# Hoisting the S5 skip term out of the token loop and moving the state update to GpSimd

## The edit

The skip term `d * h` is put into `X[kc]` for all tokens of a chunk ahead of its token loop, and a tile only adds `PY` to it. The six operations of 128x4 that form the carried state go from VectorE to GpSimd (`ttp` is `tt` on GpSimd), and the two large GpSimd products `QQ[2]`, `QQ[3]` are issued behind them.

```diff
+                def ttp(out_t, out_ap, a_t, a_ap, b_t, b_ap, op):
+                    pool(lambda q: q.tensor_tensor(out=out_ap, in0=a_ap, in1=b_ap, op=op), [a_t, b_t], [out_t])
...
+                    dve(lambda q: q.tensor_tensor(out=X[kc].ap[:, 0:ncol], in0=X[kc].ap[:, 0:ncol], in1=P_RSTD.ap[:, 0:ncol], op=ALU.mult),
+                        [X[kc], P_RSTD], [X[kc]])
+                    dve(lambda q: q.tensor_scalar(out=X[kc].ap[:, 0:NPS], in0=X[kc].ap[:, 0:NPS], scalar1=DA.ap[:, 0:1], scalar2=DS.ap[:, 0:1],
+                                                  op0=ALU.mult, op1=ALU.add), [X[kc], DA, DS], [X[kc]])
+                    if has_s:
...
                     for t_idx, (ti, c0, C) in enumerate(tile_order):
...
-                        pool(lambda q: q.tensor_tensor(out=qv(2), in0=trv, in1=aiv, op=ALU.mult), [TTR, AIM], [QQ[2]])
-                        pool(lambda q: q.tensor_tensor(out=qv(3), in0=tiv, in1=arv, op=ALU.mult), [TTI, ARE], [QQ[3]])
                         if not smp:
...
-                            tt(m1, m1.ap, TTR, lr_(TTR), ARE, lr_(ARE), ALU.mult)
-                            tt(m2, m2.ap, TTI, lr_(TTI), AIM, lr_(AIM), ALU.mult)
+                            ttp(m1, m1.ap, TTR, lr_(TTR), ARE, lr_(ARE), ALU.mult)
+                            ttp(m2, m2.ap, TTI, lr_(TTI), AIM, lr_(AIM), ALU.mult)
...
-                            dve(lambda q: q.tensor_tensor(out=xr_dst, in0=m1.ap, in1=m2.ap, op=ALU.subtract), [m1, m2, ARE, AIM], [XPR])
-                            tt(m1, m1.ap, TTR, lr_(TTR), AIM, lr_(AIM), ALU.mult)
-                            tt(m2, m2.ap, TTI, lr_(TTI), ARE, lr_(ARE), ALU.mult)
-                            dve(lambda q: q.tensor_tensor(out=xi_dst, in0=m1.ap, in1=m2.ap, op=ALU.add), [m1, m2, ARE, AIM], [XPI])
+                            pool(lambda q: q.tensor_tensor(out=xr_dst, in0=m1.ap, in1=m2.ap, op=ALU.subtract), [m1, m2, ARE, AIM], [XPR])
+                            ttp(m1, m1.ap, TTR, lr_(TTR), AIM, lr_(AIM), ALU.mult)
+                            ttp(m2, m2.ap, TTI, lr_(TTI), ARE, lr_(ARE), ALU.mult)
+                            pool(lambda q: q.tensor_tensor(out=xi_dst, in0=m1.ap, in1=m2.ap, op=ALU.add), [m1, m2, ARE, AIM], [XPI])
...
+                        pool(lambda q: q.tensor_tensor(out=qv(2), in0=trv, in1=aiv, op=ALU.mult), [TTR, AIM], [QQ[2]])
+                        pool(lambda q: q.tensor_tensor(out=qv(3), in0=tiv, in1=arv, op=ALU.mult), [TTI, ARE], [QQ[3]])
...
-                        tt(YT, YT.ap[:, 0:C], X[kc], X[kc].ap[:, c0:c0 + C], P_RSTD, P_RSTD.ap[:, c0:c0 + C], ALU.mult)
-                        if not smp:
-                            dve(lambda q: q.scalar_tensor_tensor(out=YT.ap[:, 0:C], in0=YT.ap[:, 0:C], scalar=DA.ap[:, 0:1], in1=PY.ap[:, 0:C],
-                                                                 op0=ALU.mult, op1=ALU.add), [YT, DA, PY], [YT])
-                            dve(lambda q: q.tensor_scalar(out=X[kc].ap[:, c0:c0 + C], in0=YT.ap[:, 0:C], scalar1=DS.ap[:, 0:1], scalar2=None, op0=ALU.add),
-                                [YT, DS], [X[kc]])
...
+                        dve(lambda q: q.tensor_tensor(out=X[kc].ap[:, c0:c0 + C], in0=X[kc].ap[:, c0:c0 + C], in1=PY.ap[:, 0:C], op=ALU.add),
+                            [X[kc], PY], [X[kc]])
```

More of the change, by code:

```diff
@@ L1045, in s5_layer @@
                         [MOD, S5D], [DS])
+                    dve(lambda q: q.tensor_tensor(out=X[kc].ap[:, 0:ncol], in0=X[kc].ap[:, 0:ncol], in1=P_RSTD.ap[:, 0:ncol], op=ALU.mult),
[3 more added lines that the diff above has]
+                    if has_s:
+                        xs3 = X[kc].ap[:, NPS:NT].rearrange("p (s t) -> p s t", t=4)
+                        dve(lambda q: q.tensor_tensor(out=xs3, in0=xs3, in1=s17(DA.ap[:, 1:17]), op=ALU.mult), [X[kc], DA], [X[kc]])
+                        dve(lambda q: q.tensor_tensor(out=xs3, in0=xs3, in1=s17(DS.ap[:, 1:17]), op=ALU.add), [X[kc], DS], [X[kc]])
                     tile_order = [t_ for t_ in toktiles if t_[0] == 8] + [t_ for t_ in toktiles if t_[0] != 8]
```

## The program it belongs to

```python
def s5_mixer(h, s_re, s_im, ...):
    bu_re = einsum('btgc,gpc->btgp', u, bb_re)      # and bu_im
    ...                                             # first step: add lambda * old state
    _, _, xr, xi = associative_scan(combine, (a_re, a_im, bu_re, bu_im), axis=1)
    y = einsum('btgp,gcp->btgc', xr, c_re) - einsum('btgp,gcp->btgc', xi, c_im)
    y = y.reshape(bsz, t_, D_MODEL) + d_skip * h    # h = modulate(rmsnorm(x), shift, scale)
    z = gelu(y)
    return (z @ w_glu_a) * sigmoid(z @ w_glu_b), xr[:, -1], xi[:, -1]
```

## Where the time went without the edit

| what | us |
|---|---|
| time before, median of 2 runs | 14062.87 (13871.25 to 14254.48) |
| profiled execution, its own time | 13646.54 |
| its span, slowest of 8 cores | 13644.9 |
| stretch 4000 to 6600 us of the span (S5, first pass): VectorE / PE / GpSimd busy | 1441.20 / 723.93 / 411.42 |
| stretch 10700 to 12050 us (S5, second pass): VectorE / PE / GpSimd busy | 869.72 / 573.53 / 333.36 |
| granted TensorE clock in both S5 stretches, as a share of full speed | 0.50 |

### One profiled run, no edit

How to read it: one execution, slowest core, us unless ns; L and a number is a source line. 1 busy time by engine, 2 the same in 40 slices (tenths; PEclk the granted TensorE clock), 3 DMA queues, 4 the chain that set the end, 5 groups by cost and what they waited for, 6 DMA issues and landing times.

```text
span 13644.9 us, 137728 instructions; the slowest of 8 cores (13582.1 to 13644.9 us)
## 1 busy us (share of the span) xinstructions
PE 7738.9 (57%) x45889; PEld 4092.7 (30%) x45889; DVE 5251.3 (38%) x10491; ACT 2117.3 (16%) x4906; POOL 1912.2 (14%) x2123
## 2 busy tenths in 40 slices
PE   1145665599622222222859955565898344446997
PEld 1123343244311111111424423332343222222443
DVE  0032333422355555555242242343222666653223
ACT  0012211110112222222110112211101211111001
POOL 2211120010011111111100101110010122220110
PEclk9966666799855555555879977677999555558998
DMA  9932332345400000000344533333454000014554
GB/s 142 161 83 45 50 53 44 85 69 74 91 22 21 21 21 21 21 21 20 53 93 70 75 116 41 30 33 81 68 75 93 27 19 15 16 25 88 78 77 93
DMA packets 823511, 795.03 MB, mean 58 GB/s; under 512 B 239362, under 2 KB 749666, under 8 KB 818451
## 3 DMA queue, kind: packets, MB, share of 16 engines
q0 software_dynamic: 691920, 593.89, 28.3%
q1 hardware_dynamic: 130900, 192.33, 4.9%
HBM read 1140.45 MB, written 132.28 MB: 93 GB/s over the span
## 4 chain that ended last, share of the span: by engine, by line
PE 48%; DVE 17%; DMA 12%; issue 9%; ACT 7%; POOL 6%; DVEq 1%; SPq 0%; ACTq 0%; POOLq 0%
PE ps L387 48%; DVE RW L1067 4%; DMA RW<-w_ada 4%; POOL RW L1104 3%; POOL RW L1103 2%; DMA RH<-xscr 2%; ACT RW L1083 1%; DVE RW L499 1%; ACT RW L1081 1%; DVE RW L937 1%; DVE RX L539 1%; DVE RH L501 1%; DVE RT L937 1%; DMA RW<-s5tab 1%; DMA s5tab<-RW 1%
## 5 line engine op out<-in xcount | busy, mean ns | idle before, releaser
L387 PE MATMUL ps<-RH,RW 128*128 128x512 bf16 (+2 forms) x16592 | 2564.8, 315 | 942.1 <-DMA RW<-w_ada 515.9
L387 PE MATMUL ps<-RB,RW 128*128 128x512 bf16 (+1 forms) x14080 | 2524.7, 343 | 79.9 <-DMA RW<-w_glu_a 43.5
L387 PEld LDWEIGHTS ps<-RH,RW 128*128 128x128 bf16 x16592 | 1237.0, 100 | 2264.2 <-issue 1015.6
L387 PEld LDWEIGHTS ps<-RB,RW 128*128 128x128 bf16 x14080 | 1184.3, 98 | 1417.1 <-issue 91.5
L387 PE MATMUL ps<-RW 128*128 128x128 bf16 (+1 forms) x4352 | 582.3, 297 | 1253.5 <-DVE RW L1097 707.8
L387 PE MATMUL ps<-RC,RW 128*128 128x128 bf16 (+1 forms) x4352 | 581.6, 299 | 781.0 <-DVE RW L1067 777.9
L619 DVE TENSOR_TENSOR RB<-RT 128x512 bf16<-128x512 f32 (+1 forms) x640 | 383.3, 599 | 1534.1 <-ACT RT L618 1494.1
L1103 POOL TENSOR_TENSOR RW<-RW 128x512 bf16<-128x512 f32 (+1 forms) x272 | 374.4, 1377 | 3572.1 <-ACT RW L1083 2423.7
L387 PEld LDWEIGHTS ps<-RW 128*128 128x128 bf16 x4352 | 430.9, 134 | 1405.3 <-issue 1398.9
L618 ACT ACTIVATE RT<-ps 128x512 f32<-128x512 f32 (+1 forms) x640 | 307.1, 521 | 3162.6 <-PE ps L387 3109.0
L387 PEld LDWEIGHTS ps<-RC,RW 128*128 128x128 bf16 (+1 forms) x4352 | 410.7, 131 | 1127.2 <-issue 1118.4
(11 more groups left out here) (207 smaller groups left out, 7597.5 us busy)
## 6 DMA issues: line engine op xcount, KB each, us to landing
RW<-w_up POOLq DMA_DIRECT2D x256, 512.0 KB, 11.6
RW<-w_down POOLq DMA_DIRECT2D x256, 512.0 KB, 9.9
RW<-w_ada POOLq DMA_DIRECT2D x192, 512.0 KB, 16.9
xscr<-RX POOLq DMA_DIRECT2D x64, 544.0 KB, 6.1
RH<-xscr SPq DMA_DIRECT2D x64, 544.0 KB, 5.2
RW<-w_in POOLq DMA_DIRECT2D x128, 256.0 KB, 6.0
xscr<-RX POOLq DMA_DIRECT2D x64, 512.0 KB, 5.4
RH<-xscr SPq DMA_DIRECT2D x64, 512.0 KB, 4.8
```

The source lines that it names most:

```text
L387: return c.op("pe", lambda q: q.matmul(out_ap, lhsT=lap, rhs=rap, start=start, stop=stop), [lt, rt], [out_t], signal=sig)
```

## Forecast, written ahead of the run

Bound by each S5 tile's chain through all engines: 1.6 - 0.5 - 0.46 = +0.6 us a tile, about +155 us over 256 tiles, +45 us hoisted work, together +200 on 13871.25: 14070 us, range 13780 to 14420.

## On the chip

Slower: a run takes 2.6% more time than it did.

The kernel became slower: 14139.88 us (median, 14041.11 to 14767.73) against 14073.4 us (13651.73 to 14386.77). The ratio of comparable runs is 1.0257, with a 95% interval of 1.0184 to 1.033: slower beyond doubt, while the interval leaves open whether it is by more than 2%. The profiled execution took 14059.03 us where the one before took 13646.54, 412 us more.

The account below looks back on a forecast made before the run.

Parts of the forecast that it names:

- this path: S5 prompt tile: last ScalarE copy, two GpSimd products (1.39, 1.71 us), last 13 PY matmuls, then VectorE's tile end (0.66 us).
- the likeliest case: Whole kernel: 14070 us, 1.4% more, within 2% of the time before; chance 0.55.
- the middle execution: Whole kernel: 13871.25 us, the middle of three known executions (13646.54, 13871.25, 14254.48), taken as the forecast's start.
- The six operations: S5 tile, GpSimd ahead of its products: six at 0.218 us, about 1.3, with waits perhaps 1.6 us added.
- its way to a clearly slower kernel: S5 tile: VectorE's two products hold GpSimd's small operations up, +1.7 us a tile, 14350 us; slower by over 2%: 0.38.
- The shorter end of the tile: S5 tile end on VectorE: one of two operations goes, L1067 starts sooner, about 0.46 us a tile gained.
- The two large products without VectorE beside them: S5 tile, GpSimd: both products meet less VectorE work, an estimated gain of 0.5 us for both.
- The hoisted work on whole chunks: 32 chunk passes: an estimated 2 us of VectorE work each, part under table loads, +45 us.

## Review

### Why the prediction was wrong

The main cause: the change put six small state operations ahead of GpSimd's two large products, and the matmuls into `PY` wait for the second of these. In a prompt tile 2.47 us of GpSimd work came onto the path, work that on VectorE had run beside it; 0.87 us of this is time in which VectorE's two products hold the first two of the six up. Issuing the two products first again, with everything else of the change kept, took a tile from 12.85 to 11.35 us (11.39 before the change), and both S5 passes from 4697 to 4265 us (4299 before).

The prediction had this path and its direction: slower, by 0.6 us a tile and 200 us in all, 14070 us, 1.4%, most likely within 2%. Measured were 1.46 us a tile, 399 us in the S5 passes and 2.57% (1.84 to 3.30), so the size was off by a factor of two or more. The median of 14139.88 us lies within the range of 13780 to 14420 us, and whether the likeliest case, within 2%, holds is left open by the interval. That 14070 us lies so near the measured times is luck: the 200 us were added to the middle execution of 13871.25 us, while the profiled executions went from 13646.54 to 14059.03, so a start 225 us too high made up for a growth 212 us too small. The terms for a tile one by one:

- **The six operations, put at 1.6 us.** This was the step that failed. They took 2.47 us. With VectorE held back from its products until the new state was written, the same six took 1.60 us, as forecast. That this came out is in part luck: the price of 0.218 us behind it is a mean with a few long ones in it, and the medians are 0.164 us on VectorE and 0.200 on GpSimd. What was left out of the likeliest case is that VectorE's `QQ[0]` and `QQ[1]` start in the same moment as the first two of the six: each of these took 0.65 to 0.72 us instead of 0.20. The prediction named this hold-up as its way to a clearly slower kernel, gave it +1.7 us a tile (1.46 measured) and kept it out of the sum, although the trace of before showed the same thing on the other engine. VectorE's own first pair of 128x4 operations took 1.29 us beside GpSimd's second product, which ran from 11208.23 to 11209.94, and the next pair, alone, 0.24:

```profile
11208.74 1.29 DVE L937 TENSOR_TENSOR RT<-RW 128x4 f32<-128x4 f32 x2
11210.40 0.24 DVE L937 TENSOR_TENSOR RT<-RW 128x4 f32<-128x4 f32 x2
```

- **The shorter end of the tile, put at -0.46 us.** This, too, was sized too large: it was -0.17 in the changed kernel, and -0.23 with the skip term hoisted and the state operations left on VectorE. The prediction took the next tile's first VectorE product as free to follow at once; in the trace it then waits 0.21 us for that tile's own first matmul, which stands behind the matmuls into `PY` on TensorE. With VectorE's second operation gone, that wait set the start, 0.29 us later than forecast.
- **The two large products without VectorE beside them, put at -0.5 us.** Right: 3.07 to 2.48 us, -0.59, though its reason holds for both products and not the second alone: both ran beside VectorE before (1.39 and 1.71 us), and each takes 1.26 us without it.
- **Not counted:** GpSimd's first operation starts 0.32 us sooner after the last ScalarE copy, because it reads only the real part of what ScalarE writes. And each of the 16 sample tiles grew by 1.88 us, from 20.07, because there the two large products now stand behind the transfers of the sample state; issued first again, with all else of the change kept, a sample tile took 18.99 us.
- **The hoisted work on whole chunks, put at +45 us.** Too high as far as is known: in the second pass it cost some 10 us with the skip term hoisted and the state operations left on VectorE, and about 27 us in the changed kernel, set against the one with only the state operations moved. In the first pass differences between cores hide it.

Put together for one tile: 1.6 - 0.5 - 0.46 = 0.64 us as forecast, 0.87 for the hold-up, 0.29 for the end of the tile, less 0.32 for the earlier start and 0.09 for the products, and 0.06 between the first product and the last copy: 1.45 us, where 1.46 were measured.

### What to carry to other kernels

Moving work to the engine with the lower busy share pays only where it lands off the path: GpSimd was 14% busy over the whole kernel, but in each tile it was the engine whose last product released the matmuls. When work is moved to such an engine, issue it behind what others wait for; here that one choice of order was worth 1.5 us of a 12.85 us tile. And an operation that runs beside another engine's should be priced by a row in which the two overlap, since the wait shows as a longer operation and not as idle time.

### What the runs showed of the hardware

VectorE and GpSimd operations that both read two inputs from SBUF held each other up, in either direction. In the changed kernel GpSimd's first two 128x4 operations took 0.65 to 0.725 us beside VectorE's two products (0.69 us each), against at most 0.208 us with these products held back until the six were done. With the GpSimd products first, VectorE's `QQ[1]` took 1.75 us instead of 0.69 beside GpSimd's first product, which itself took 1.52 us against 1.26 alone.

The Trainium skill says so in "SBUF — State Buffer", section "Who interferes with whom": a VectorE instruction with two SBUF inputs contends with a GpSimd instruction that reads SBUF, and the one that comes later is blocked rather than slowed. The trace agrees, with the 0.725 us against 0.208 us above: a 128x4 operation of 0.2 us is held for most of a 128x512 one.
